# A transformer layer's gate rounds and two chunk openings put in another order

### Which function is being tuned?

```python
h = rmsnorm(x, g_norm1) * (1 + sc1) + sh1
gq, gk, gv, gr, gaf, gab, sq, sk, sv, gate_a, gate_b = _split_in(h @ w_in)
o_gla, st_f, st_b = gla_mixer(gq, gk, gv, gr, gaf, gab, ...)
...
merged = jax.nn.sigmoid(gate_a) * (o_gla @ w_branch_a) + jax.nn.sigmoid(gate_b) * (o_swa @ w_branch_b)
x = x + gt1 * (merged @ w_out)
h2 = rmsnorm(x, g_norm2) * (1 + sc2) + sh2
x = x + gt2 * expert_choice_ffn(h2, w_router, w_exp_gate, w_exp_up, w_exp_down)
```

### Which lines change?

Three orders are changed. After the fourth product of a round VectorE multiplies all five banks, each into a buffer of its own, and then does the five additions; TensorE's next product waits for the multiplication of a bank, not for its addition. After the last round, the split of the output projection's first three pieces stands ahead of the merge, and the transposes of the merged rows stand between the pieces of the output projection's first product, one tile after each of pieces 1 to 5. In the GLA stage, the split of the fourth chunk's first three pieces stands ahead of the squares, the root and the reciprocal of the last head.

```diff
@@ -268,7 +268,7 @@
         mT_last = {12 + k: mTc[:, k, :] for k in range(4)}
         sg = area(15424, NT, BANK)
         mrow = area(27216, NT, BANK)
-        mtmp = area(29776, BANK)
+        mtmp = [area(13056 + BANK * b, BANK) for b in range(4)] + [area(29776, BANK)]
         x1 = area(0, NT, D)
         gt1 = area(13312, 2, D)
         wtmp = area(27216, NT, BANK)
@@ -1122,35 +1122,43 @@
 
             pe.wait_ge(pv_cp, len(units))
 
-            def merged_transposes(n):
-                for b in range(NT):
-                    pe.wait_ge(gt_dve, n * 10 + (2 * NT + b + 1))
-                    pe.wait_ge(mt_cp, n * NT + (1 if b < 3 else b - 1))
-                    for q in range(4):
-                        mm = pe.transpose(ps[:, 5 + b % 3, q * P:(q + 1) * P], mrow[:, b, q * P:(q + 1) * P], ident)
-                    mm.then_inc(mt_pe, 1)
+            def merged_transpose(n, b):
+
+                pe.wait_ge(gt_dve, n * 10 + (2 * NT + b + 1))
+                pe.wait_ge(mt_cp, n * NT + (1 if b < 3 else b - 1))
+                for q in range(4):
+                    mm = pe.transpose(ps[:, 5 + b % 3, q * P:(q + 1) * P], mrow[:, b, q * P:(q + 1) * P], ident)
+                mm.then_inc(mt_pe, 1)
 
             def gate_products(n, before):
                 for q, (first, n_k) in enumerate(GATE_PIECES):
                     def bank_free(b):
                         if q == 0:
-                            pe.wait_ge(gt_dve, n * 10 + (b + 1))
+                            if before is not None:
+                                pe.wait_ge(dve2_step, n * NT + (b + 1 - NT))
                         elif q == 2:
                             pe.wait_ge(gt_dve, n * 10 + (NT + b + 1))
                         else:
                             pe.wait_ge(gt_act, n * 10 + (5 * (q // 2) + b + 1))
                     product(P_GATE + first, n * 48, n_k, bank_free, gt_pe)
                     if q == 0 and before is not None:
-                        merged_transposes(before)
+                        for b in range(NT):
+                            merged_transpose(before, b)
 
             gate_products(0, None)
             with pe.Fori(1, 4) as n:
                 gate_products(n, n - 1)
-            merged_transposes(3)
+
+            def first_out_bank(b):
+                pe.wait_ge(dve2_step, 3 * NT + b + 1)
+
+            def with_merged(k):
+                if 1 <= k <= NT:
+                    merged_transpose(3, k - 1)
+
+            product(P_OUT, 0, KT, first_out_bank, wo_pe, with_merged)
             pe.wait_ge(mt_cp, 4 * NT + 1)
-
-            pe.wait_ge(gt_dve, 9 * NT)
-            with pe.Fori(0, 4) as n:
+            with pe.Fori(1, 4) as n:
                 def bank_free(b):
                     pe.wait_ge(wo_rd, n * NT + (b + 1))
                 product(P_OUT, n * KT, KT, bank_free, wo_pe)
@@ -1408,10 +1416,11 @@
                     out_squares(s // 2 - 1)
                 if s == 4:
                     mod_part(0)
+            act.wait_ge(o_pe, 3 * 2 * GH)
+            act.wait_ge(st_out, 16 * 2 * GH)
+            sp.chunk(4, 0, AHEAD)
             out_squares(GH - 1)
             act.activation(rs_gla[:, :], rs_gla[:, :], ACT.Sqrt, scale=1.0 / GV, bias=epsb[:, :]).then_inc(o_sq, 1)
-            act.wait_ge(st_out, 16 * 2 * GH)
-            sp.chunk(4, 0, AHEAD)
             mod_part(1)
             for c in range(3):
                 for k in range(AHEAD, KT):
@@ -1478,12 +1487,11 @@
             mod_part(2)
 
 
-            def merged_copies(n):
-                act.wait_ge(mT_free, n + 1)
-                for b in range(NT):
-                    act.wait_ge(mt_pe, n * NT + (b + 1))
-                    act.activation(mTc[:, :, b * P:(b + 1) * P],
-                                   ps[:, 5 + b % 3, :].rearrange("p (k t) -> p k t", k=4), ACT.Copy).then_inc(mt_cp, 1)
+            def merged_copy(n, b):
+
+                act.wait_ge(mt_pe, n * NT + (b + 1))
+                act.activation(mTc[:, :, b * P:(b + 1) * P],
+                               ps[:, 5 + b % 3, :].rearrange("p (k t) -> p k t", k=4), ACT.Copy).then_inc(mt_cp, 1)
 
             def gates_act(n, first, last):
                 gate_split(sp, n, 0, AHEAD, KT)
@@ -1493,7 +1501,9 @@
                         bank_done(act, gt_pe, n * 4 + q, b, n * 48 + (P_GATE + sum(GATE_PIECES[q]) - 1))
                         act.activation(sg[:, b, :], ps[:, b, :], ACT.Sigmoid).then_inc(gt_act, 1)
                     if q == 0 and not first:
-                        merged_copies(n - 1)
+                        act.wait_ge(mT_free, n)
+                        for b in range(NT):
+                            merged_copy(n - 1, b)
                     gate_split(sp, n, q + 1, AHEAD, 8)
                     if q == 0:
                         gate_split(sp, n, 2, 0, KT)
@@ -1505,9 +1515,14 @@
             with act.Fori(1, 3) as n:
                 gates_act(n, False, False)
             gates_act(3, False, True)
-            merged_copies(3)
             out_pieces(sp, act, 0, 0, AHEAD)
-            with act.Fori(0, 3) as n:
+            act.wait_ge(mT_free, 4)
+            for b in range(NT):
+                out_pieces(sp, act, 0, AHEAD + b, AHEAD + b + 1)
+                merged_copy(3, b)
+            out_pieces(sp, act, 0, AHEAD + NT, KT)
+            out_pieces(sp, act, 1, 0, AHEAD)
+            with act.Fori(1, 3) as n:
                 out_pieces(sp, act, n, AHEAD, KT)
                 out_pieces(sp, act, n + 1, 0, AHEAD)
 
@@ -1862,7 +1877,6 @@
                     rope_q(4 + u)
 
             dve.wait_ge(kv_st, 32)
-            ch2 = Chain(dve, dve2_step)
             def gates_dve(n, last):
                 gate_split(sp, n, 0, AHEAD, KT)
                 gate_split(sp, n, 1, 0, 8)
@@ -1875,18 +1889,21 @@
                 gate_split(sp, n, 3, 0, 8)
                 if not last:
                     gate_split(sp, n + 1, 0, 0, AHEAD)
+                else:
+                    out_pieces(sp, dve, 0, 0, AHEAD)
+                dve.wait_ge(ar_st, 16)
+                dve.wait_ge(gt_dve, n * 10 + 2 * NT)
                 for b in range(NT):
                     bank_done(dve, gt_pe, n * 4 + 3, b, n * 48 + (P_GATE + sum(GATE_PIECES[3]) - 1))
                     dve.wait_ge(gt_act, n * 10 + (NT + b + 1))
-                    dve.wait_ge(gt_dve, n * 10 + (2 * NT + b))
-                    ch2.step(dve.tensor_tensor(mtmp, ps[:, b, :], sg[:, b, :], ALU.mult))
-                    dve.tensor_tensor(mrow[:, b, :], mrow[:, b, :], mtmp, ALU.add).then_inc(gt_dve, 1)
+                    dve.tensor_tensor(mtmp[b], ps[:, b, :], sg[:, b, :], ALU.mult).then_inc(dve2_step, 1)
+                for b in range(NT):
+                    dve.wait_ge(dve2_step, n * NT + (b + 1))
+                    dve.tensor_tensor(mrow[:, b, :], mrow[:, b, :], mtmp[b], ALU.add).then_inc(gt_dve, 1)
 
             gate_split(sp, 0, 0, 0, AHEAD)
             with dve.Fori(0, 3) as n:
-                ch2.enter(n, NT)
                 gates_dve(n, False)
-                ch2.leave(3)
             gates_dve(3, True)
 
             def out_dve(n, last):
@@ -1907,7 +1924,6 @@
                     dve.wait_ge(sq_part, NT)
                     dve.tensor_scalar(part[:, 1, 0:NT], part[:, 0, 0:NT], 1.0 / D, EPS, ALU.mult, ALU.add).then_inc(n2_b, 1)
 
-            out_pieces(sp, dve, 0, 0, AHEAD)
             dve.wait_ge(wo_ld, 16 * 2)
             dve.wait_ge(xr_ld, 16 * NT)
             with dve.Fori(0, 3) as n:
```

### What does the profiler show before the change?

The page is one execution under the profiler, slowest core; times in us unless marked ns, Lnnn a source line. Parts: engine busy times, 40 slices in busy tenths (PEclk is TensorE's granted clock), DMA queues, the critical chain, the costliest instruction groups (busy, mean ns, idle before and its releaser), DMA issues.

```text
span 3035.9 us, 38227 instructions
## 1 busy us (share of the span) xinstructions
PE 2861.1 (94%) x14205; PEld 2105.7 (69%) x14205; DVE 1930.5 (64%) x2046; ACT 1605.2 (53%) x1937; POOL 280.0 (9%) x182
## 2 busy tenths in 40 slices
PE   6999889999899999999999987999999999999993
PEld 4788538899558878787878874666666666666662
DVE  2436645444874444444435456888888888888884
ACT  4245324443664443343433343777777777777773
POOL 0000010000011000000000001111112211211111
PEclk9999999999999999999999998999999999999996
DMA  9812572221242222222252249999999999999994
GB/s 377 288 57 80 199 269 98 89 73 56 72 165 82 74 87 84 69 91 78 86 204 83 83 182 387 396 395 396 388 390 387 380 380 392 387 378 387 390 390 171
DMA packets 148489, 684.70 MB, mean 226 GB/s; under 512 B 13940, under 2 KB 14020, under 8 KB 82620
## 3 DMA queue, kind: packets, MB, share of 16 engines
q1 hardware_dynamic: 134928, 613.45, 52.8%
q0 software_dynamic: 11408, 69.78, 7.2%
q10 hardware_dynamic: 2064, 0.26, 0.1%
HBM read 651.91 MB, written 31.60 MB: 225 GB/s over the span
## 4 chain that ended last, share of the span: by engine, by line
PE 89%; DVE 6%; DMA 2%; ACT 1%; issue 1%; POOL 0%; DVEq 0%; ACTq 0%; POOLq 0%; SPq 0%
PE ps L793 37%; PE ps L1236 23%; PE ps L1263 12%; PE ps L812 4%; PE ps L819 3%; PE ps L737 1%; PE ps L1209 1%; DMA ring<-w_mod 1%; DVE soft L1837 1%; DVE ar L1835 1%; PE ps L927 1%; PE ps L1088 1%; PE ps L1173 1%; PE ps L755 1%; PE ps L962 1%
## 5 line engine op out<-in xcount | busy, mean ns | idle before, releaser
L793 PE MATMUL ps<-split_weights,split_tokens 128*128 128x512 f32 x5040 | 1163.0, 392 | 19.6 <-DVE ar L1883 8.0
L793 PEld LDWEIGHTS ps<-split_weights,split_tokens 128*128 128x128 f32 x5040 | 948.5, 189 | 228.3 <-issue 14.7
L429 DVE TENSOR_TENSOR split_weights<-ring,split_weights 128x512 fp32r<-128x512 f32 x384 | 267.3, 696 | 712.4 <-ACT split_tokens L426 702.7
L1236 PE MATMUL ps<-split_experts,split_xsT 128*80 128x512 f32 x3072 | 709.4, 393 | 4.8 <-DVE split_experts L1978 4.8
L425 ACT ACTIVATE split_weights<-ring 128x512 fp32r<-128x512 f32 x384 | 242.7, 632 | 745.0 <-PE ps L793 630.4
L1236 PEld LDWEIGHTS ps<-split_experts,split_xsT 128*80 128x80 f32 x3072 | 455.6, 148 | 256.7 <-DVE split_experts L1978 5.8
L1978 DVE TENSOR_TENSOR split_experts<-hT,split_experts 128x2048 fp32r<-128x2048 f32 x240 | 547.9, 2289 | 75.1 <-ACT split_experts L1558 74.9
L1558 ACT ACTIVATE split_experts<-hT 128x2048 fp32r<-128x2048 f32 x240 | 460.4, 1919 | 153.0 <-PE ps L1236 112.7
L1263 PE MATMUL ps<-split_experts,split_hidT 128*80 128x512 f32 x1536 | 361.0, 394 | 0.0
L1263 PEld LDWEIGHTS ps<-split_experts,split_hidT 128*80 128x80 f32 x1536 | 225.9, 149 | 121.5
L432 DVE TENSOR_TENSOR split_tokens<-hT,split_tokens 128x640 fp32r<-128x640 f32 x304 | 248.8, 818 | 0.0
(11 more groups left out here) (256 smaller groups left out, 1933.7 us busy)
## 6 DMA issues: line engine op xcount, KB each, us to landing
ring<-w_mod SPq DMA_DIRECT2D x96, 1024.0 KB, 6.6
hT<-w_exp_gate SPq DMA_DIRECT2D x80, 1024.0 KB, 6.9
hT<-w_exp_up SPq DMA_DIRECT2D x80, 1024.0 KB, 7.1
hT<-w_exp_down SPq DMA_DIRECT2D x80, 1024.0 KB, 9.4
ring<-w_in SPq DMA_DIRECT2D x64, 1024.0 KB, 5.1
ring<-w_exp_gate SPq DMA_DIRECT2D x32, 1024.0 KB, 8.0
ring<-w_exp_up SPq DMA_DIRECT2D x32, 1024.0 KB, 10.4
ring<-w_exp_down SPq DMA_DIRECT2D x32, 1024.0 KB, 7.7
```

The source lines that it names most:

```text
L429: a = self.eng.tensor_tensor(spW[:, s, 1, :], raw, spW[:, s, 0, :].bitcast(F32), ALU.subtract)
L793: mm = pe.matmul(ps[:, b, :], spX[:, s, x, b * P:(b + 1) * P], spW[:, s, w, :], start=(k == 0 and x == w), stop=(k == n_k - 1 and x == 1))
L1236: mm = pe.matmul(ps[0:CAP, bank + i, :], xsT[:, x, k, :], spE[:, s, w, col:col + BANK], start=(k == 0 and x == w), stop=(k == KT - 1 and x ...
```

### What were the times without the change?

| | before |
| --- | --- |
| time, median of 3 runs | 3043.48 us |
| time of the profiled execution | 3037.74 us |
| its span | 3035.9 us |
| mean granted TensorE clock | 0.978 |
| TensorE matmul busy | 2861.1 us (94%) |
| VectorE busy | 1930.5 us (64%) |
| ScalarE busy | 1605.2 us (53%) |
| chain that ended last, TensorE's share | 89% |
| chain, VectorE's share | 6% |

### What was expected?

The prediction took TensorE to bound the kernel around the change, with short handovers between products. Its terms, -8.0 us for the gate rounds, +3.5 for the output projection and 0 for the fourth chunk, gave -4.5 us: 3039.0 us, range 3034.5 to 3043.5.

### Did it help?

About level: a run takes 0.32% less time than it did.

The changed kernel takes 3033.25 us (median of 6 runs, 3032.23 to 3034.39), the kernel before in the same series 3043.29 us (6 runs, 3040.7 to 3044.28): a ratio of 0.9968, 95% interval 0.9955 to 0.9981, or about 10 us less (5.8 to 13.7 us). The forecast was 3039.0 us.

The account below looks back on a forecast made before the run.

Parts of the forecast that it names:

- The gate rounds: Between two gate rounds: TensorE's 15 waits for VectorE's additions, 8.0 us in three handovers, nearly all go with multiplications first: -8.0 us.
- The output projection: At its opening: the 9.5 us earlier start buys nothing, as the fourth piece still waits for gate rows; costs 3.5 us.
- the clock's term: At the output projection's opening: the slow clock stretch, hidden under the wait before, now follows it: +2.6 us.
- The 11 us forecast for this: At the output projection's opening: TensorE does its three pieces by 1583, then idles about 11 us.
- Three transposes: At the output projection's opening: three of five tiles' transposes fall behind the wait, about 0.3 us each: +0.9 us.
- The fourth chunk: At its opening: ScalarE's split waits for the ring's weights, so moving the squares gains nothing, and three pieces cover them: 0.
- The feared delay of the fourth piece: In the fourth chunk: squares and root, about 5 us of ScalarE, hold back its fourth piece; with longer slow clock, about 3047 us.
- The sum: Whole kernel: -8.0 + 3.5 = -4.5 us, giving 3039.0 us.

### Why was the prediction right about the mechanisms and wrong about the size?

The main cause of the measured 10 us is the order of multiplications and additions in the gate rounds: with that part alone the kernel took 3032.85 us instead of 3042.24, and the gate stage was 11.3 us shorter in its trace. Before, VectorE gave TensorE a PSUM bank every 1.45 us in a handover between two rounds; now it gives one every 0.6 us, and TensorE, which needs 0.69 us a bank, runs through. The whole change took 3033.25 us and makes the same stage 11.4 us shorter; its two other parts gave nothing.

- **The gate rounds were forecast at -8.0 us, and they gave -11.4.** This step failed: it named the right cause and took the listed waits for the whole loss. The loss is VectorE's pace against TensorE's, 1.45 us a bank against 0.69, four times, and a first wait of 0.74 us: 3.78 us in each of three handovers. Only 2.66 us of that stand in the trace as waits. The other 1.12 us are booked as busy, because the three matmuls behind a wait lasted 0.96 to 0.98 us instead of 0.69. The forecast had both rates at hand, 0.69 us for an instruction of VectorE and for TensorE's three matmuls. The chain that ended last had it all along: before, it lies on VectorE during the handover, and from 1232.02 to 1238.56, in 6.54 us, TensorE did 12 matmuls worth 2.76 us. The Trainium skill, in Perfetto Trace Analysis (its opening note), calls matmul busy time a bad metric for how close a kernel is to its limit, because matmuls are pipelined. This case agrees that it says little: TensorE's busy time is 2861.1 us before and 2860.9 us after, in profiled executions whose spans are 4.0 us apart, and with 10 us between the medians.
- **The output projection was forecast to lose 3.5 us in spite of a start 9.5 us earlier, and it lost 3.1.** The mechanism of this step held. Its terms missed in opposite directions, so that the sum came closer than the clock's term did. After the change, the output projection's fourth piece (128 input rows of a product) still waited for the rows of gate gt1: VectorE began to split it 21.4 us after GpSimd had asked for x (21.3 before), and TensorE stood still for 11.7 us. The 11 us forecast for this were counted only to the start of VectorE's split; to the matmul that needs it (1595.15 before) they would have been 12. The slow clock behind the wait cost 1.5 us (5.12 us for a piece, where the next took 3.67) where 2.6 were forecast. Three transposes cost 0.4 us each (3.86 us from the start of one piece to the next, less 3.46 in an unbroken stretch) where 0.3 were forecast. With the 0.1 us by which the gate rows landed later that is 2.8 of the 3.1 us; the rest is not placed. With VectorE's waits for the gate rows and the x rows moved behind its splits, the kernel took 3017.31 us, and that stretch was 13.4 us shorter: the earlier start had been lost to these waits, of which the gate rows' ended last.
- **The fourth chunk was forecast at 0, and no effect was seen.** With only this part changed the kernel measured a ratio of 0.9999 (0.999 to 1.0009), and the stretch up to the chunk's first matmul took 14.35 us, before 14.38. The forecast said that ScalarE's split waits for the weights in the ring. The row it read shows 6.30 us of idleness before the split and names no transfer; the trace with only this part changed does, with 26.47 us of waiting for them, as ScalarE no longer works through the squares first. The feared delay of the fourth piece did not come either: TensorE does not wait for it.
- **The sum** was -4.5 us; by the stages it should have been -11.4 + 3.1 = -8.3 us, or 3035.2 us, which lies inside the range. So the gate rounds' term is what took the forecast out by the most. Between 8.3 us and the measured 10 us (5.8 to 13.7) lie 1.7 us inside the interval of the timing, and nothing in the traces claims them; against the median of all 22 runs of the kernel before, 3042.24 us, the change is worth 9.0 us. The range of 9 us left little room for such a spread: those 22 runs lie between 3036.99 and 3046.84 us, and the stretch up to the fourth chunk alone varies by 3.9 us between the six traces (456.55 to 460.43), with the profiled execution of before at its short end.

### What carries over to other kernels?

Price a handover by the two engines' paces, or from the end of the unbroken stretch ahead of it to the start of the one behind it, less the matmuls between at the unbroken rate. The listed waits alone leave out what the trace books as busy. Before an engine's work is moved earlier, follow its next pieces to whoever makes them: three pieces ready early are worth nothing if the fourth stands, in program order, behind a wait for something that only a later instruction needs. Put such a wait at its first user; here this was worth 13.4 us, more than the whole change.

### What did the runs show of the hardware that was not expected?

- A group of three 128x512 matmuls behind a wait of 0.47 to 0.74 us took 0.96 to 0.98 us at a granted clock of 1.00, against 0.69 in an unbroken stretch.
- A wait of 3.17 us (with the gate order alone) was followed by 12 matmuls in 4.54 us and by a mean granted clock of 0.74; behind a wait of 0.52 us at the same place, in the kernel before, 12 took 3.02 us at 1.00. TensorE had begun its three pieces 1.7 us earlier, counted from the load of x, and took 0.9 us less for them, while the gate rows that the fourth waits for landed as late as before. That lengthened the wait, and a new slow stretch came with it: 1.7 us of the 11.3 went back so.
- The price of the slow clock behind one and the same wait varies: the fourth piece took 5.12 us in the changed kernel behind 11.7 us of idleness, and 6.10 us behind 7.5 us with the output projection's order alone; the next piece took 3.67 us in both.
